# The order of the third norm's steps on ScalarE and VectorE in a two-layer decoder trunk

## The chip, the cores and the metric

The kernel runs on one core of a Trainium2 chip, as one launch. The metric is the device time of that launch in microseconds (us). The chip is trn2; the other cores are idle.

## The reference, cut to what matters

Two layers, each of three sub-layers with a norm ahead and a norm behind. The stretch of this document lies between the second and the third sub-layer:

```python
for l in range(DEPTH):                      # DEPTH 2, x is (1, 512, 1024) f32
    g = norm_g[l]
    ...
    x = x + rms_norm(memory_attention(rms_norm(x, g[2]), mem_n, x_wq[l], x_wkv[l], x_wo[l]), g[3])
    h = rms_norm(x, g[4])
    f = jnp.square(jax.nn.relu(h @ w_up[l])) @ w_down[l]
    x = x + rms_norm(f, g[5])
```

`memory_attention` ends with a product by `x_wo` (1024 x 1024). `w_up` is 1024 x 4096, `w_down` 4096 x 1024. `rms_norm` divides a row by the root of its mean square and multiplies by a gain.

## The kernel before, in words

The 512 tokens are four row tiles of 128 (t = 0 to 3). Activations are kept transposed, features in partitions (`hT`), weights come in blocks of 512 rows by 512 columns. Every float32 product is made of three matmuls: an operand is split in a high part (`w_hi`, `hT_hi`) and the rest (`w_lo`, `hT_lo`), and hi x hi, lo x hi and hi x lo are summed in PSUM (lines 546 to 548). The high part is written by ScalarE (`split_hi`, line 898, instruction at 905), the low one by VectorE (`split_lo`, line 1145, instruction at 1149), which waits for the high one.

There are two buffers for weight blocks. A block may be loaded when the block two before it has its low part, and its high part may be written when TensorE has done with the block two before it. The results of a job go to the PSUM banks `proj` 0 to 3, one for each tile, and a bank may be overwritten when it was read.

The four engines and SyncE each run a program of their own, written out in the order in which the instructions are to run, with semaphores between them. An instruction that waits holds all behind it on its engine.

Around the third norm TensorE does, in order:
- the job `wo1` (right half of the branch's columns), two blocks by four tiles in the order EARLY_PAIR (line 153), whose last tile is tile 3 of the second block. Behind tile 3 of the first block it transposes the normed row tile 0, behind tile 2 of the second the normed row tile 1 (`turn_normed`, matmuls at line 575)
- `first_up` (line 798), the job `up0`: first the tokens of row tiles 0 and 1 (256 columns) through the first block, tiles 0 to 3, then through the second block, tiles 0 to 3, with the transposes of the normed row tiles 2 and 3 behind its tiles 0 and 1; then the tokens of row tiles 2 and 3. Tile t of the first block waits until the bank t is released by VectorE's `gain` of row tile t (line 811). The first block waits for its `w_lo`, and so does the second.

ScalarE and VectorE follow two lists that are written out by hand, N3_ACT and N3_DVE (lines 105 and 106). A letter is a kind of step and a digit its row tile or weight block:
- e: on ScalarE the sum of squares of the branch's right half (`empty`, `branch_squares`, line 925); on VectorE the product of that half with the gain, out of PSUM (`gain`, line 1194), which waits for ScalarE's sum and releases the bank
- x: on VectorE the addition of the normed branch to the residual (`update`, line 1202), which waits for the root of e; on ScalarE the sum of squares of the new row tile (`sum_squares`, line 914)
- n: on VectorE the normed row tile (`norm`, line 1165), which waits for the root of x
- w: ScalarE's or VectorE's half of the split of weight block 0 or 1 of `up0`
- h: the high or low part of the transposed row tile (`turn_hi`, line 932; `turn_lo`, line 1210)

GpSimd (POOL) makes the roots, in the order of the e and x of N3_ACT: two instructions for e (`branch_root`, lines 1514 and 1517) and two for x (`root`, lines 1497 and 1500), and then sets `ys` to zero for the MLP (line 1590) when x of row tile 3 is done. SyncE issues the loads of the weight blocks.

```python
                for what, t in N3_DVE:
                    if what == "e":
                        gain(l, "e2", 1, t)
                    elif what == "x":
                        update(l, "e2", t)
                    elif what == "n":
                        norm(l, ("n3", t), xs[:, t])
                    elif what == "h":
                        turn_lo(l, ("n3", t), hT_hi, hT_lo, t)
                    else:
                        split_lo(l, HEAD_BLOCKS + t)
```

Of the kernel before, what the change touches and what calls it, by code (L numbers as in the profile page):

```python
# [97 lines left out]
def steps(text):  # L98

    return [(step[0], int(step[1])) for step in text.split()]  # L100
# [1 line left out]

N3_ACT = steps("e0 e1 x0 x1 w0 h0 e2 h1 x2 e3 w1 x3 h2 h3")
N3_DVE = steps("e0 x0 e1 x1 n0 n1 w0 h0 h1 e2 x2 e3 x3 w1 n2 n3 h2 h3")


def stats_order():
    order = [("n1", t) for t in range(T)]  # L110
    order += [("e1", t) for t in range(T)] + [("n2", t) for t in range(T)]
    order += [("e2" if what == "e" else "n3", t) for what, t in N3_ACT if what in "ex"]
    return order + [("e3", t) for t in range(T)]
# [126 lines left out]
def trunk(nc, x, mem, positions, norm_g, w_in, sgu_w, sgu_b, sgu_ln_g, sgu_ln_b, w_out,  # L240
          x_wq, x_wkv, x_wo, w_up, w_down, c_ident, c_logcount, c_upper, c_decay, c_inv, out):
    weights = {"w_in": w_in, "w_out": w_out, "x_wq": x_wq, "x_wkv": x_wkv, "x_wo": x_wo}
    with ExitStack() as ctx:
# [644 lines left out]
        def _(act):  # L888
# [196 lines left out]
            with act.Fori(0, DEPTH) as l:  # L1085
# [13 lines left out]

                for what, t in N3_ACT:  # L1100
                    if what == "e":
# [15 lines left out]
        def _(dve):  # L1117
# [332 lines left out]
            with dve.Fori(0, DEPTH) as l:  # L1450
# [15 lines left out]

                for what, t in N3_DVE:
                    if what == "e":
# [17 lines left out]
        def _(pool):  # L1486
# [15 lines left out]
            def branch_halves(l, links, e):  # L1502

                pool.wait_ge(half_summed, nth(half_summed, l, BRANCHED[e, T - 1] + 1))
                pool.sem_inc(waits_passed, 1)
                nc.gpsimd.tensor_scalar(half_mean[:], half_sum[:], EPS, None, ALU.add).then_inc(pool_link, 1)  # L1506
                pool.wait_ge(pool_link, nth(pool_link, l, next(links)))
                pool.sem_inc(waits_passed, 1)
# [37 lines left out]
            with pool.Fori(0, DEPTH) as l:  # L1546
# [34 lines left out]
                branch_halves(l, links, "e2")  # L1581
                for what, t in N3_ACT:
                    if what == "e":
# [36 lines left out]
```

## Time and profile before

| | |
|---|---|
| median of 3 runs | 1605.77 us |
| lowest and highest run | 1604.2 and 1606.79 us |
| span of the profiled execution, first to last instruction | 1603.6 us |
| mean granted clock of TensorE in it | 0.997 |
| PE busy | 1567.5 us, 98% |
| DVE busy | 698.4 us, 44% |
| ACT busy | 575.3 us, 36% |
| POOL busy | 172.9 us, 11% |

PE is TensorE (PEld its weight loads, which run beside its matmuls), DVE VectorE, ACT ScalarE, POOL GpSimd. The profile is of one execution; it gives its span, and no time of its own around it. Times in the timelines are counted from the start of that span. Layer 1 repeats layer 0 some 789 us later. A row of a timeline gives the start, the duration, the engine, the line, the instruction, what it writes and reads, and in brackets how long the engine had been idle and what ended that. A matmul's end is modelled, and the next matmul starts before it: a 256-column matmul is given 0.28 us and the next one follows 0.12 us after its start. The granted clock is a share of 2.4 GHz.

### The profile page before, as it was taken

What the parts mean: (1) busy time and instruction counts of PE and PEld (TensorE: products, weight loads), DVE (VectorE), ACT (ScalarE), POOL (GpSimd) and SP (SyncE); (2) the same over time, 40 slices, a digit from 0 to 9 for tenths busy, and PEclk for the clock granted to TensorE, in tenths of its full rate; (3) what the DMA queues carried; (4) which work ended last, traced back from release to release, by engine and by line L of the source; (5) the groups of instructions that cost most, each with busy time, mean ns of one, the idle gap of its engine ahead of it and who ended that gap; (6) DMA issues with size and microseconds to landing.
All of it is one profiled execution on the core that took longest, in us unless ns stands there. A gap on an engine that the chain in (4) does not pass through costs nothing.

```text
span 1603.6 us, 21583 instructions
## 1 busy us (share of the span) xinstructions
PE 1567.5 (98%) x8008; PEld 1325.3 (83%) x8008; DVE 698.4 (44%) x840; ACT 575.3 (36%) x870; POOL 172.9 (11%) x195
## 2 busy tenths in 40 slices
PE   5999999999999999999999999999999999999997
PEld 5978798888888888888888788988888988888886
DVE  5323256624464342434571233656246433434345
ACT  5335333534343231313352443335344322232232
POOL 2001620300110000000030017102001100000001
PEclk9999999999999999999999999999999999999999
DMA  6332122431123322233333122125202323323332
GB/s 240 115 96 79 60 87 73 144 119 53 54 79 105 105 85 99 96 125 107 109 124 112 59 86 90 56 82 181 79 27 79 106 79 105 99 84 105 126 110 79
DMA packets 79966, 156.40 MB, mean 98 GB/s; under 512 B 3584, under 2 KB 19712, under 8 KB 79872
## 3 DMA queue, kind: packets, MB, share of 16 engines
q1 hardware_dynamic: 78000, 149.98, 28.3%
q10 hardware_dynamic: 1440, 3.56, 0.6%
q0 software_dynamic: 432, 1.57, 0.3%
q8 instruction: 62, 1.02, 0.3%
q14 instruction: 32, 0.26, 0.1%
HBM read 153.01 MB, written 2.10 MB: 97 GB/s over the span
## 4 chain that ended last, share of the span: by engine, by line
PE 91%; DVE 3%; issue 2%; ACT 2%; DMA 1%; POOL 0%; DVEq 0%; ACTq 0%; POOLq 0%; SPq 0%
PE proj L546 27%; PE proj L548 27%; PE proj L547 27%; PE work L595 2%; PE work L575 2%; PE work L611 1%; PE work L603 1%; PE work L729 1%; PE work L708 1%; PE work L683 1%; ACT w_hi L905 1%; DVE w_lo L1149 1%; DMA w_raw<-in_x_wkv_dram 1%; ACT x_probs L992 0%; DVE x_top L1331 0%
## 5 line engine op out<-in xcount | busy, mean ns | idle before, releaser
L1149 DVE TENSOR_TENSOR w_lo<-w_raw,w_hi 128x2048 fp32r<-128x2048 f32 (+1 forms) x137 | 301.3, 2199 | 487.6 <-ACT w_hi L905 484.9
L905 ACT ACTIVATE w_hi<-w_raw 128x2048 fp32r<-128x2048 f32 (+1 forms) x137 | 250.0, 1825 | 490.0 <-PE proj L548 483.9
L546 PE MATMUL proj<-hT_hi,w_hi 128*128 128x512 f32 (+1 forms) x800 | 298.9, 374 | 4.5 <-DVE w_lo L1149 4.5
L548 PE MATMUL proj<-hT_hi,w_lo 128*128 128x512 f32 (+1 forms) x800 | 297.9, 372 | 0.0
L547 PE MATMUL proj<-hT_lo,w_hi 128*128 128x512 f32 (+1 forms) x800 | 297.8, 372 | 0.0
L546 PE MATMUL proj<-w_hi,hT_hi 128*128 128x512 f32 (+1 forms) x640 | 240.5, 376 | 1.3 <-DVE hT_lo L1210 1.3
L548 PE MATMUL proj<-w_hi,hT_lo 128*128 128x512 f32 (+1 forms) x640 | 232.6, 363 | 0.0
L547 PE MATMUL proj<-w_lo,hT_hi 128*128 128x512 f32 (+1 forms) x640 | 231.9, 362 | 0.0
L546 PE MATMUL proj<-w_hi,uT_hi 128*128 128x512 f32 x512 | 202.8, 396 | 0.0
L548 PE MATMUL proj<-w_hi,uT_lo 128*128 128x512 f32 x512 | 202.6, 396 | 0.0
L547 PE MATMUL proj<-w_lo,uT_hi 128*128 128x512 f32 x512 | 202.5, 396 | 0.0
L546 PEld LDWEIGHTS proj<-hT_hi,w_hi 128*128 128x128 f32 x800 | 150.7, 188 | 31.2 <-DVE w_lo L1149 4.9
L548 PEld LDWEIGHTS proj<-hT_hi,w_lo 128*128 128x128 f32 x800 | 150.7, 188 | 26.3
L547 PEld LDWEIGHTS proj<-hT_lo,w_hi 128*128 128x128 f32 x800 | 150.7, 188 | 26.1
L546 PEld LDWEIGHTS proj<-w_hi,hT_hi 128*128 128x128 f32 x640 | 120.6, 188 | 13.5 <-issue 1.7
L548 PEld LDWEIGHTS proj<-w_hi,hT_lo 128*128 128x128 f32 x640 | 120.1, 188 | 12.8
L547 PEld LDWEIGHTS proj<-w_lo,hT_hi 128*128 128x128 f32 x640 | 120.6, 188 | 11.5
L548 PEld LDWEIGHTS proj<-w_hi,uT_lo 128*128 128x128 f32 x512 | 96.2, 188 | 23.2
L547 PEld LDWEIGHTS proj<-w_lo,uT_hi 128*128 128x128 f32 x512 | 96.2, 188 | 23.0
L546 PEld LDWEIGHTS proj<-w_hi,uT_hi 128*128 128x128 f32 x512 | 96.2, 188 | 23.0
L1506 POOL TENSOR_SCALAR half_mean<-half_sum 128x4 f32<-128x4 f32 x6 | 1.4, 233 | 921.2 <-ACT half_squares L919 921.2
L1432 DVE TENSOR_TENSOR ys<-proj,ys 128x512 f32<-128x512 f32 x64 | 44.0, 690 | 66.2 <-PE proj L548 65.5
(156 smaller groups left out, 1677.5 us busy)
## 6 DMA issues: line engine op xcount, KB each, us to landing
w_raw<-in_w_up_dram SPq DMA_DIRECT2D x32, 1024.0 KB, 5.4
w_raw<-in_w_down_dram SPq DMA_DIRECT2D x32, 1024.0 KB, 5.0
w_raw<-in_w_in_dram SPq DMA_DIRECT2D x28, 768.0 KB, 4.4
w_raw<-in_x_wkv_dram SPq DMA_DIRECT2D x17, 1024.0 KB, 5.1
w_raw<-in_w_out_dram SPq DMA_DIRECT2D x8, 1024.0 KB, 5.3
w_raw<-in_x_wq_dram SPq DMA_DIRECT2D x8, 1024.0 KB, 5.0
w_raw<-in_x_wo_dram SPq DMA_DIRECT2D x8, 1024.0 KB, 5.0
gains<-in_norm_g_dram SPq DMA_DIRECT2D x13, 512.0 KB, 6.0
```

What stands on the lines that cost most here:

```text
L546: nc.tensor.matmul(dst, l_hi, r_hi, start=first, stop=False)
L547: nc.tensor.matmul(dst, l_hi, r_lo, start=False, stop=False)
L548: return nc.tensor.matmul(dst, l_lo, r_hi, start=False, stop=last)
L575: mm = nc.tensor.transpose(work[:, 2 * (n % 2) + half, k * P:(k + 1) * P], src[:, c * P:(c + 1) * P], ident[:])
L595: nc.tensor.matmul(work[:, u % 2, 0:n], qaT[lo:lo + HD, h // 2, t * P:(t + 1) * P], kaT[lo:lo + HD, h // 2, 0:n], start=True, stop=True).t ...
L603: mm = nc.tensor.transpose(work[:, 2, j * P:(j + 1) * P], probs[:, u % 2, j * P:(j + 1) * P], ident[:])
L611: mm = nc.tensor.matmul(work[:, 3, h * HD:(h + 1) * HD], probsT[:, u % 2, j * P:(j + 1) * P], va[:, j, h * HD:(h + 1) * HD], start=(j == 0 ...
L683: mm = nc.tensor.matmul(work[:, 2, h * HD:(h + 1) * HD], innerT[:, h], vc[:, c, h * HD:(h + 1) * HD], start=(c == 0), stop=True, skip_grou ...
L708: mm = nc.tensor.matmul(work[:, u % 2, i * MEM:(i + 1) * MEM], qxT[:, c, t * P:(t + 1) * P], kmT[:, c, :], start=(k == 0), stop=(k == 1))
L905: nc.scalar.activation(w_hi[:, slot, :, 0:cols], w_raw[:, slot, :, 0:cols], ACT.Copy).then_inc(w_hi_done, 1)
L1149: nc.vector.tensor_tensor(w_lo[:, slot, :, 0:cols], w_raw[:, slot, :, 0:cols], w_hi[:, slot, :, 0:cols].bitcast(F32), ALU.subtract).then_i ...
L1432: nc.vector.tensor_tensor(part_y, proj[:, t], part_y, ALU.add).then_inc(added, 1)
```

## The change

Two lists of steps get another order. In ScalarE's, w1 moves ahead of e3. In VectorE's, n2 and w1 move ahead of e3 and x3. GpSimd's order comes from the e and x of ScalarE's list, and those keep theirs.

```diff
-N3_ACT = steps("e0 e1 x0 x1 w0 h0 e2 h1 x2 e3 w1 x3 h2 h3")
-N3_DVE = steps("e0 x0 e1 x1 n0 n1 w0 h0 h1 e2 x2 e3 x3 w1 n2 n3 h2 h3")
+N3_ACT = steps("e0 e1 x0 x1 w0 h0 e2 h1 x2 w1 e3 x3 h2 h3")
+N3_DVE = steps("e0 x0 e1 x1 n0 n1 w0 h0 h1 e2 x2 n2 w1 e3 x3 n3 h2 h3")
```

## Rows read from the trace of the kernel before

**Rows 1.** The page, busy time by engine and the chain that ended last

```profile
PE 1567.5 (98%) x8008; PEld 1325.3 (83%) x8008; DVE 698.4 (44%) x840; ACT 575.3 (36%) x870; POOL 172.9 (11%) x195
...
PE 91%; DVE 3%; issue 2%; ACT 2%; DMA 1%; POOL 0%; DVEq 0%; ACTq 0%; POOLq 0%; SPq 0%
```

**Rows 2.** Who waited for whom on PE: us in total, times, longest

```profile
PE proj L546 <- DVE w_lo L1149: 7.4, 4, 2.8
```

**Rows 3.** Timeline of PE, layer 0: start, us, instruction, idle before

```profile
450.02 0.28 PE L546 MATMUL proj<-hT_hi,w_hi 128*128 128x256 f32 x1
...
453.86 0.39 PE L546 MATMUL proj<-hT_hi,w_hi 128*128 128x256 f32 x1 [2.24 <-DVE w_lo L1149]
...
455.39 1.04 PE L575 MATMUL work<-ident,hs 128*128 128x128 f32 x8
...
457.69 1.04 PE L575 MATMUL work<-ident,hs 128*128 128x128 f32 x8
458.48 0.36 PE L546 MATMUL proj<-hT_hi,w_hi 128*128 128x256 f32 x1
...
461.43 0.28 PE L546 MATMUL proj<-hT_hi,w_hi 128*128 128x256 f32 x1
```

**Rows 4.** Timeline of ACT, the same stretch

```profile
447.13 1.06 ACT L914 ACTIVATE squares<-xs 128x1024 bf16<-128x1024 f32 x1 [3.19 <-DVE xs L1202]
...
448.18 0.58 ACT L925 ACTIVATE squares<-proj 128x512 bf16<-128x512 f32 x1
448.66 0.19 ACT L925 ACTIVATION_READ_ACCUMULATOR squares<-proj 128x1 f32 x1
448.75 1.91 ACT L905 ACTIVATE w_hi<-w_raw 128x2048 fp32r<-128x2048 f32 x1
```

**Rows 5.** Timeline of DVE, the same stretch

```profile
445.81 1.28 DVE L1202 SCALAR_TENSOR_TENSOR xs<-ys,rstd,xs 128x1024 f32<-128x1024 f32 x1
448.88 0.69 DVE L1194 TENSOR_TENSOR ys<-proj,gains 128x512 f32<-128x512 f32 x1 [1.79 <-ACT squares L925]
450.31 1.29 DVE L1202 SCALAR_TENSOR_TENSOR xs<-ys,rstd,xs 128x1024 f32<-128x1024 f32 x1 [0.74 <-POOL rstd L1517]
451.52 2.29 DVE L1149 TENSOR_TENSOR w_lo<-w_raw,w_hi 128x2048 fp32r<-128x2048 f32 x1
453.72 1.28 DVE L1165 SCALAR_TENSOR_TENSOR hs<-xs,rstd,gains 128x1024 f32<-128x1024 f32 x1
455.44 1.29 DVE L1165 SCALAR_TENSOR_TENSOR hs<-xs,rstd,gains 128x1024 f32<-128x1024 f32 x1 [0.44 <-POOL rstd L1500]
...
458.96 1.29 DVE L1210 TENSOR_TENSOR hT_lo<-work,hT_hi 128x512 fp32r<-128x512 f32 x2 [1.01 <-ACT hT_hi L932]
```

**Rows 6.** Timeline of POOL, the same stretch

```profile
448.84 0.55 POOL L1500 TENSOR_TENSOR rstd<-meansq,minus_half 128x1 f32<-128x1 f32 x1 [0.18 <-POOL meansq L1497]
449.36 0.19 POOL L1514 TENSOR_TENSOR meansq<-sumsq,half_mean 128x1 f32<-128x1 f32 x1
...
452.98 0.88 POOL L1497 TENSOR_SCALAR meansq<-sumsq 128x1 f32<-128x1 f32 x1 [2.70 <-ACT squares L914]
454.04 1.37 POOL L1500 TENSOR_TENSOR rstd<-meansq,minus_half 128x1 f32<-128x1 f32 x1 [0.18 <-POOL meansq L1497]
```

**Rows 7.** Timeline of PE, layer 1, the same place

```profile
1242.99 0.39 PE L546 MATMUL proj<-hT_hi,w_hi 128*128 128x256 f32 x1 [2.28 <-DVE w_lo L1149]
```

**Rows 8.** Timeline of PE at the start of layer 1

```profile
815.62 0.58 PE L546 MATMUL proj<-memT_hi,w_hi 128*128 128x256 f32 x1 [2.78 <-DVE w_lo L1149]
...
820.91 1.39 PE L575 MATMUL work<-ident,hs 128*128 128x128 f32 x8
822.06 0.37 PE L546 MATMUL proj<-memT_hi,w_hi 128*128 128x256 f32 x1
```

**Rows 9.** Windows: stretch; busy PE, PEld, DVE, ACT, POOL; PEclk, DMA, GB/s

```profile
453.90:461.40 7.50, 7.50 (x64) 7.50 (x65) 4.89 (x6) 2.18 (x4) 4.85 (x2) 1.00 0.43 141
815.60:821.00 5.40, 5.38 (x25) 5.38 (x26) 3.97 (x3) 1.62 (x3) 4.68 (x6) 0.50 0.56 197
```

## The prediction

> **What bounds the kernel now.** I read the page first: PE is busy for 1567.5 of the 1603.6 us of the span and makes 91% of the chain that ended last [rows 1]. Only time in which PE stands still, or runs slowly, can change the total. Then the waits of PE: its largest wait inside the layers is for VectorE's `w_lo`, 7.4 us in four waits [rows 2]. Three of them matter here: 2.24 us at the first block of the MLP of layer 0 [rows 3], 2.28 us at the same place of layer 1 [rows 7], both in the stretch that the change reorders, and 2.78 us at the start of layer 1, which it leaves alone [rows 8].
>
> The timelines show why PE waits there. PE finishes the last tile of wo1 and starts the first block of up0, half of the tokens, tiles 0 to 3. Tile 3 starts at 450.02, after its PSUM bank has been released by the gain of row tile 3 (e3 of VectorE, 448.88 + 0.69 = 449.57) [rows 3, 5]. So e3 is in time by 0.45 us. Then PE needs the second weight block (w1). ScalarE's half of it runs at 448.75, directly behind x2 and e3 [rows 4]; VectorE's half runs at 451.52, behind e3 and x3, and ends at 453.81, and PE goes on at 453.86 [rows 3, 5]. In this stretch two things must reach PE: e3 first, w1 1.4 us later (12 matmuls at 0.12 us, tile 3).
>
> **The change, part by part.** No instruction is added or removed. The time comes from the new order.
>
> *ScalarE.* w1 may not start before the last tile of wo1 has been read, and no more may e3, since both wait for that tile. It was done by 445.7 (tile 3 of the next block starts at 450.02, three tiles of 12 matmuls at 0.12 us ahead of it), well before x2 ended. So w1 takes e3's place at 448.18, only 0.57 us earlier, and ends at 448.18 + 1.91 = 450.09. e3 starts about 1.82 us behind w1's start, at 450.00, and its sum is read by 450.67 (448.85 - 448.18 = 0.67 later) [rows 4].
>
> *VectorE.* n2 now stands ahead of w1. Its root is ready at 448.84 + 0.55 = 449.39 [rows 6], and an operation follows its root by 0.03, so n2 runs at 449.42. The next instruction of the queue follows such an operation after 1.21 (450.31 to 451.52): w1 at 450.63. It ends at 452.92, 0.89 earlier than before. The gain e3 follows 2.20 behind the start of w1 (451.52 to 453.72), at 452.83, and ends at 453.52 [rows 5]. Before, it ended at 449.57.
>
> *PE.* Tile 3 of the first block is queued in front of everything that w1 releases. It now waits for e3 until 453.57, 3.55 us past its old start. By the trace's way of counting (the idle 2.24 began at 451.62, one tile of 1.44 after the end that it will have now, 450.18) the new wait reads 3.39 us. Tile 3 then takes the 1.53 of a tile after a stop (453.86 to 455.39), so the second block starts at 455.10 instead of 453.86, and w1 has long been there. Since that block now does not start from a standstill, it saves 0.1. **Sum: 1.14 us per layer, 2.3 us for the two.**
>
> *The root of e3.* It would start at 450.86 on POOL. The nearest row is the root of n3 of tile 3, whose first part, begun beside VectorE's w1, took 0.88 instead of 0.19 and ended at 453.86 as w1 ended [rows 6]. So I let e3's root start its second part after 452.97, and end by 453.70. x3 then starts at 453.73; bounds: 453.62 if POOL were free (the gain's own pace), 453.73 if not. It makes a tenth.
>
> *The last norm.* From the start of x2 to the end of its root takes 449.39 - 445.81 = 3.58 [rows 5, 6]. From 453.73 that is 457.31, and n3 runs from 457.34 to 458.63. PE wants it for the transposes behind the second tile of the second block: before at 457.69, now 1.14 later, at 458.83 [rows 3]. It is in time, by some 0.1 us after the signal's way. The half that follows starts at 462.57 and needs the low half of tile 3, which came 2.56 after those transposes began (457.69 to 460.25) [rows 3, 5]: 461.4, in time.
>
> *What else moves.* The load that waits for w1 starts 0.9 earlier; ScalarE can use it only when PE has done with w1, a whole half of the tokens later (past 461.43 [rows 3]): nothing, and if that cover were gone it would be a gain. POOL's clearing of `ys` starts about 2 us later, and the down blocks that need it come far behind: nothing. No queue of SP is reordered.
>
> *The clock.* After the wait of 2.78 us PE ran at a granted clock of 0.50 (1.2 of 2.4 GHz) [rows 8, 9]; after that of 2.24 us it ran at 1.00 [rows 3, 9]. The new waits of 3.39 us are longer than either. The price from rows: 24 matmuls of this form took 5.29 us (815.62 to 820.91) where 24 took 2.95 (458.48 to 461.43), and eight transposes 1.15 where others took 0.79 [rows 3, 8]: 2.34 + 0.36 = 2.7 us for one fall. Bounds for the two waits: 0 and 5.4. The nearest row by length is the one that fell, which speaks for a fall at both; but I have one fall only, and a fall that comes late costs less of PE's work. I take half of it, 2.7 for both.
> The Trainium skill (TensorE: Matmul & The Clock Gate, Why this matters for your kernels) warns that an idle gap between bursts of matmuls throws TensorE back to 1.2 GHz. By that rule alone both falls are paid in full, 2.3 + 5.4 = 7.7 us. The 2.78 us wait of the trace agrees, those of 2.24 and 2.28 do not.
>
> **Sum.** 2.3 + 2.7 = 5.0 us over the profiled execution, whose span is 1603.6: 1608.6. The median of the runs, 1605.77, lies 2.2 above that span, and the runs spread over 2.6 us, about the price of one fall. If the 2.2 lie outside the span, the new time is 1610.8; if they are falls at these very waits in other executions, they are in the 5.0 already, and it is 1608.6. Between them I take **1609.5**, 3.7 us or 0.23% slower. A difference under 0.2% (3.2 us) is about what a measurement cannot tell from none.
>
> **The rivals.**
> *The clock holds as often as before.* Only the longer wait is left: 1605.77 + 2.3 = 1608.1, not measurably slower. For it: two of three waits kept the clock. Against it: the one that fell is the nearest in length. It decides as soon as fewer than one fall is added over the two layers (0.9 us of them are enough to pass 3.2). Chance 0.36.
> *The bank does not hold PE.* If tile 3's bank were free at 450.02, PE would meet w1 0.89 earlier in each layer: 1605.77 - 1.8 = 1604.0. The gain would have to end 3.5 us earlier than it can behind w1 and n2. Chance 0.04.
> *The last norm is late.* If the root of n3 of tile 3 meets VectorE's work again, as in the rows (0.88 and 1.37 for 0.19 and 0.55), it comes 1.51 later, of which 0.1 is covered: 2.8 more for both layers, 1605.77 + 5.1 = 1610.9. Against it: VectorE's queue then holds nothing ahead of that norm. Chance 0.06.
> *It doesn't do what it says.* w1 cannot pass ahead of PE's last tile, and if VectorE's order came out as it was, nothing moves: 1605.8. Chance 0.02.
>
> **How the numbers follow.** Forecast case 0.52. It lies only 0.5 us over the bound, so I give 0.42 of it to slower and 0.10 to same. The first rival gives 0.32 to same, 0.03 to slower and 0.01 to faster, the second is split evenly, the third is slower, the fourth same. That makes slower 0.51, same 0.46, faster 0.03. The range runs from below the clock rival (1608.1 less a run's scatter of 1.3) to 1613.5 less 1, where both falls are paid nearly in full: 1606.8 to 1612.5.
>
> **What would show it.** Right: PE's tile 3 of the first block waits for the gain in both layers, 3.4 us instead of 2.2 for w_lo; w_lo ends 0.9 earlier; the second block starts 1.1 to 1.2 later; no wait before the last transposes; a granted clock of 0.50 behind at least one of the two waits. Wrong: the wait of PE still named after w_lo, or shorter than 2.2; clock 1.00 in both places with a time over 1609; a wait before the transposes of tile 3.

## The result and the profile after

The changed kernel takes 1608.68 us (median of 20 runs, 1606.7 to 1611.85), the kernel before 1605.78 us (20 runs, 1604.14 to 1607.58). The ratio is 1.002, with a 95% interval of 1.0014 to 1.0026: slower by about 2.9 us or 0.18%, just under the bound of 0.2% (3.2 us). The forecast was 1609.5, and it gave 0.51 to a time over that bound and 0.46 to one within it.

The profiled execution of the changed kernel took 1610.53 us, and its span is 1608.7 us, 5.1 over that of the kernel before; so 1.8 us lie outside its span.

The waits of PE, where one row has become two (us in total, times, longest; before in [rows 2]):

```profile
PE proj L546 <- DVE ys L1194: 6.8, 2, 3.4
PE proj L546 <- DVE w_lo L1149: 5.0, 2, 2.8
```

The bank of tile 3 is a new wait of 6.8 us in two equal parts. The wait for `w_lo` has lost the two parts that it had in this stretch; the 5.0 us that are left are the wait at the start of layer 1 (2.82) and one of 2.15 at the start of the program, where the kernel before waits 0.15. The change does not touch either place. PE's timeline of layer 0, which answers to [rows 3], and the same place of layer 1, which answers to [rows 7]:

```profile
456.03 0.38 PE L546 MATMUL proj<-hT_hi,w_hi 128*128 128x256 f32 x1 [3.41 <-DVE ys L1194]
...
457.57 0.40 PE L546 MATMUL proj<-hT_hi,w_hi 128*128 128x256 f32 x1
...
460.12 1.47 PE L575 MATMUL work<-ident,hs 128*128 128x128 f32 x8
461.34 0.36 PE L546 MATMUL proj<-hT_hi,w_hi 128*128 128x256 f32 x1
```

```profile
1245.12 0.38 PE L546 MATMUL proj<-hT_hi,w_hi 128*128 128x256 f32 x1 [3.41 <-DVE ys L1194]
```

The wait ends at 456.03 by VectorE's `ys`, the gain e3. Twelve matmuls later, at 457.57, the second block starts with no wait at all, but its matmuls are given 0.40 us where [rows 3] have 0.28, and the eight transposes at 460.12 take 1.22 us until the next matmul instead of 0.79. ScalarE, VectorE and POOL in the same stretch (before in [rows 4], [rows 5] and [rows 6]; all starts are shifted by 2.46 against those rows, as the start of x2, 448.27 for 445.81, shows):

```profile
450.65 1.90 ACT L905 ACTIVATE w_hi<-w_raw 128x2048 fp32r<-128x2048 f32 x1
452.45 0.57 ACT L925 ACTIVATE squares<-proj 128x512 bf16<-128x512 f32 x1
```

```profile
448.27 1.29 DVE L1202 SCALAR_TENSOR_TENSOR xs<-ys,rstd,xs 128x1024 f32<-128x1024 f32 x1
451.89 1.28 DVE L1165 SCALAR_TENSOR_TENSOR hs<-xs,rstd,gains 128x1024 f32<-128x1024 f32 x1 [2.34 <-POOL rstd L1500]
453.10 2.28 DVE L1149 TENSOR_TENSOR w_lo<-w_raw,w_hi 128x2048 fp32r<-128x2048 f32 x1
455.30 0.68 DVE L1194 TENSOR_TENSOR ys<-proj,gains 128x512 f32<-128x512 f32 x1
456.19 1.28 DVE L1202 SCALAR_TENSOR_TENSOR xs<-ys,rstd,xs 128x1024 f32<-128x1024 f32 x1 [0.21 <-POOL rstd L1517]
459.82 1.28 DVE L1165 SCALAR_TENSOR_TENSOR hs<-xs,rstd,gains 128x1024 f32<-128x1024 f32 x1 [2.34 <-POOL rstd L1500]
```

```profile
453.29 2.14 POOL L1514 TENSOR_TENSOR meansq<-sumsq,half_mean 128x1 f32<-128x1 f32 x1 [1.43 <-ACT squares L925]
455.61 0.55 POOL L1517 TENSOR_TENSOR rstd<-meansq,minus_half 128x1 f32<-128x1 f32 x1 [0.18 <-POOL meansq L1514]
```

VectorE stands idle for 2.34 us, runs n2 and w_lo, and only then the gain that PE waits for. POOL's first instruction for the root of e3 takes 2.14 us instead of 0.19: it ends at 455.43, when `w_lo` has ended (455.38).

The granted clock (stretch; busy PE, PEld, DVE, ACT, POOL; PEclk; DMA), first of the changed kernel, then one stretch of the kernel before:

```profile
20.60:24.10 3.50, 3.50 (x16) 3.50 (x17) 0.00 (x0) 0.00 (x0) 0.00 (x0) 0.51 1.03 370
31.00:34.20 3.20, 3.20 (x17) 3.20 (x16) 2.63 (x3) 1.69 (x3) 2.92 (x3) 0.50 0.77 253
456.00:457.50 1.50, 1.47 (x12) 1.47 (x13) 1.28 (x1) 0.00 (x0) 0.16 (x1) 1.00 0.51 97
457.60:460.90 3.30, 3.30 (x18) 3.30 (x17) 1.08 (x1) 1.06 (x2) 1.86 (x3) 0.50 0.74 269
820.00:824.00 4.00, 3.20 (x27) 3.21 (x28) 2.54 (x3) 2.39 (x3) 3.46 (x5) 1.00 0.38 119
1246.10:1249.40 3.30, 3.30 (x17) 3.30 (x17) 0.96 (x2) 1.15 (x2) 1.29 (x3) 0.50 0.84 288
```

```profile
31.00:34.20 3.20, 3.20 (x31) 3.20 (x30) 2.76 (x3) 2.49 (x7) 2.65 (x3) 1.00 0.82 316
```

Behind each of the two long waits PE ran at 0.50 (1.2 GHz) for 3.4 us. The shift of 2.46 was made long ahead of the first instruction that the change moves. The clock was at 0.50 from 20.6 to 24.1 us and from 31 to 34.2 as well, which it was not in the profile before. When PE goes on with the second weight block, at 30.16 for 29.23, the shift is 0.93; in the stretch at 31 us PE did 17 matmuls where it did 31 before, 14 x 0.12 = 1.7 us, about the rest. That is no effect of the change.

With the start of the first block of up0 as zero, the timelines of PE give this for the two layers (the last column is the start of the second half of the tokens):

| | wait seen ahead of tile 3 | second block | second half |
|---|---|---|---|
| before | none | 8.15, 8.19 | 15.72, 15.78 |
| changed | 3.41, 3.41 | 9.43, 9.88 | 18.46, 18.42 |

So the stretch is 2.7 us longer in each layer, 5.4 in all. The 2.5 of the start go on top, and the fall of the clock at the start of layer 1 [rows 8, 9], which this execution did not have, comes off: 5.4 + 2.5 - 2.7 = 5.2, against 5.1 between the spans. The start and the start of layer 1 differ from one execution to the next, so the 5.1 is no better measure of the change than the medians are; the 2.7 for each stretch is its effect in this execution.

### The profile page after: what moved, and what is told of

Read it like the earlier page. It is cut to its first block, busy times and chain, and to the rows that moved or that the text cites. A ratio compares the mean times of both kernels' runs of the same rounds, so it can differ in the third digit from the quotient of the medians.

```text
span 1608.7 us, 21581 instructions
## 1 busy us (share of the span) xinstructions
PE 1567.8 (97%) x8008; PEld 1325.5 (82%) x8008; DVE 698.3 (43%) x840; ACT 575.3 (36%) x870; POOL 174.3 (11%) x195
## 4 chain that ended last, share of the span: by engine, by line
PE 91%; DVE 3%; issue 2%; ACT 2%; DMA 1%; POOL 0%; DVEq 0%; ACTq 0%; SPq 0%; POOLq 0%
PE proj L546 27%; PE proj L548 27%; PE proj L547 27%; PE work L595 2%; PE work L575 2%; PE work L611 1%; PE work L603 1%; PE work L729 1%; PE work L708 1%; PE work L683 1%; ACT w_hi L905 1%; DVE w_lo L1149 1%; DMA w_raw<-in_x_wkv_dram 1%; ACT x_probs L992 0%; DVE x_top L1331 0%
```

## The experiments

Each ran 10 or 11 times beside 32 or 33 runs of the kernel before on the same chip (median 1605.10 for the first four, 1605.21 for the last four).

| | median, us | ratio to before, interval | wait ahead of tile 3 | second block | second half | clock below 1.00 in the stretch |
|---|---|---|---|---|---|---|
| act_only | 1606.84 | 1.0009, 0.9999 to 1.0019 | 1.29 | 9.65 | 17.22 | none |
| dve_only | 1608.87 | 1.0026, 1.0017 to 1.0035 | 3.49 | 10.43, 9.51 | 18.5 | both layers |
| w1_alone | 1606.74 | 1.0007, 0.9998 to 1.0016 | 2.92 | 10.11, 8.93 | 17.72, 17.96 | both layers |
| after_busy | 1605.65 | 1.0005, 0.9996 to 1.0014 | 1.03 | 9.44 | 16.94 | none |
| e3_first | 1603.53 | 0.9983, 0.9974 to 0.9993 | none | 7.37 | 16.00 | none |
| e3_first_late | 1602.56 | 0.9981, 0.9972 to 0.999 | none | 7.36 | 15.36, 15.33 | none |
| before_busy2 | 1603.38 | 0.9983, 0.9973 to 0.9992 | none | 8.19 | 15.79 | none |
| best | 1602.63 | 0.9979, 0.997 to 0.9989 | none | 7.36 | 15.34 | none |

The times of the last columns are worked out as in the table above (one number where the layers agree within 0.03). The last column is read from one profiled execution of each kernel.

Two more measures are used below. The first is the mean granted clock of every execution, averaged over the runs of a kernel. At 1605 us, 3.4 us at half the clock lower it by 0.0011. (In every profile it also falls behind the last matmul, by 0.0011 to 0.0019 of the mean, where it costs nothing.)

| | mean granted clock | runs |
|---|---|---|
| before, beside the first four | 0.9964 | 33 |
| before, beside the last four | 0.9960 | 32 |
| changed | 0.9946 | 20 |
| act_only | 0.9972 | 11 |
| dve_only | 0.9944 | 11 |
| w1_alone | 0.9957 | 11 |
| after_busy | 0.9965 | 11 |
| e3_first | 0.9972 | 11 |
| e3_first_late | 0.9972 | 11 |
| before_busy2 | 0.9984 | 11 |
| best | 0.9982 | 10 |

Each mean scatters by some 0.0002 to 0.0003. The second measure is the start of layer 1, where no list was changed and only before_busy2 and best add matmuls. It is the time in the profile from the second half of the tokens in layer 0 to the first block of up0 in layer 1:

| | clock at the start of layer 1 | us |
|---|---|---|
| before | 0.50 for 6.8 us | 773.37 |
| act_only, dve_only, w1_alone, after_busy, e3_first_late | 0.50 for 3.4 us | 771.95 to 772.39 |
| changed, e3_first, before_busy2, best | 1.00 | 770.63 to 770.83 |

```profile
814.80:821.60 6.80, 5.97 (x28) 5.98 (x29) 5.34 (x4) 2.42 (x3) 6.08 (x6) 0.50 0.45 157
816.40:819.80 3.40, 3.40 (x19) 3.40 (x18) 2.50 (x3) 1.15 (x2) 3.05 (x4) 0.50 0.68 234
814.00:822.00 8.00, 7.43 (x64) 7.23 (x63) 6.63 (x4) 5.50 (x9) 7.22 (x6) 1.00 0.37 134
```

The rows are of the kernel before, of after_busy and of before_busy2. A fall of the clock there costs 1.1 to 1.8 us or 2.6 to 2.7, by how long it lasts, and it comes in six of the eight profiles in which the wait ahead of it (2.35 to 2.88 us) is not filled.

### Which list costs: act_only and dve_only

```diff
 # act_only, against the kernel before
-N3_ACT = steps("e0 e1 x0 x1 w0 h0 e2 h1 x2 e3 w1 x3 h2 h3")
+N3_ACT = steps("e0 e1 x0 x1 w0 h0 e2 h1 x2 w1 e3 x3 h2 h3")
```

> ScalarE's list as changed (w1 ahead of e3), VectorE's as before. Theory (the time comes from when VectorE's gain e3 releases the bank of tile 3 and when its w_lo comes): the sum of e3 is ready only at 450.67, so the gain ends at 451.39 instead of 449.57 and tile 3 waits 1.3 us for it; x3 follows at 451.81, w_lo at 453.02 to 455.31, and PE waits 2.2 us more. The second block starts 1.5 us later in each layer: +3.0 us, and what the clock adds. Rival (the new order on ScalarE is harmless, only VectorE's order matters): no wait for the bank, the time within 0.5 us of before.

```profile
451.16 0.38 PE L546 MATMUL proj<-hT_hi,w_hi 128*128 128x256 f32 x1 [1.29 <-DVE ys L1194]
...
455.05 0.39 PE L546 MATMUL proj<-hT_hi,w_hi 128*128 128x256 f32 x1 [2.20 <-DVE w_lo L1149]
```

Both waits stand where the theory put them, 1.29 us for the gain and 2.20 for `w_lo`, and the second block starts 1.5 us later (9.65 for 8.15). The time is 1.7 us over before, of 3.0 expected, and the interval touches 1. In the profile the stretches are 1.4 to 1.5 us longer in each layer, and a shorter fall at the start of layer 1 takes 1.4 of it back. The rival falls by the first wait: ScalarE's order alone delays the bank.

```diff
 # dve_only, against the kernel before
-N3_DVE = steps("e0 x0 e1 x1 n0 n1 w0 h0 h1 e2 x2 e3 x3 w1 n2 n3 h2 h3")
+N3_DVE = steps("e0 x0 e1 x1 n0 n1 w0 h0 h1 e2 x2 n2 w1 e3 x3 n3 h2 h3")
```

> VectorE's list as changed (n2 and w1 ahead of e3 and x3), ScalarE's as before. Theory: w1's high half is ready at 450.66 against 450.09 in the changed kernel, and n2 ends at 450.70 anyway, so w_lo starts within 0.1 us of where it does in the changed kernel. PE waits 3.4 to 3.5 us for the gain of e3 in each layer, as in the changed kernel, and the time is that of the changed kernel within 0.5 us. Rival (ScalarE's order is what costs): the time of before.

```profile
452.62 0.39 PE L546 MATMUL proj<-hT_hi,w_hi 128*128 128x256 f32 x1 [3.49 <-DVE ys L1194]
```

One wait of 3.49 us and 1608.87 us: the changed kernel, though ScalarE's list is the old one. VectorE's list alone makes the whole loss, and ScalarE's half adds nothing to it; beside VectorE's old list it would cost something by itself. The halves don't add up, since both delay one and the same gain.

### What n2 costs: w1_alone

```diff
-N3_DVE = steps("e0 x0 e1 x1 n0 n1 w0 h0 h1 e2 x2 n2 w1 e3 x3 n3 h2 h3")
+N3_DVE = steps("e0 x0 e1 x1 n0 n1 w0 h0 h1 e2 x2 w1 e3 x3 n2 n3 h2 h3")
```

> The change without moving n2: VectorE runs w1 e3 x3 n2 n3. Theory: w_lo starts at 450.12 instead of 450.63, the gain ends at 453.01 instead of 453.52, PE waits 2.9 us by the trace's count instead of 3.4, and the second block starts 0.6 us later than before in each layer instead of 1.14. So n2's place costs 0.5 us of the 1.14 in each layer, w1's place the rest: about 1.0 us under the changed kernel. Rival (n2's place is harmless because VectorE would have stood idle): the wait is 3.4 us and the time that of the changed kernel.

```profile
452.19 0.58 PE L546 MATMUL proj<-hT_hi,w_hi 128*128 128x256 f32 x1 [2.92 <-DVE ys L1194]
```

The wait is 2.92 us, half a microsecond under that of the changed kernel, as the theory had it. The first matmul behind it has 0.58 us: the clock had already fallen. The median is 1.9 us under the changed kernel's, of 1.0 expected, and 1.3 when each is held against the runs of the kernel before beside it (+1.6 and +2.9). The direction is that of the theory, but the intervals of the two ratios overlap, so the gain in time is not shown; the shorter wait is.

### What the clock costs: after_busy

Matmuls are added to the changed kernel that nobody reads:

```diff
+            def keep_busy(hi, n):
+                for _ in range(n):
+                    nc.tensor.matmul(work[:, 0, 0:256], hi[:, 0, 0:P], hi[:, 0, 0:256], start=True, stop=True)
...
                             if half == 0 and kb == 0:
+                                if t == 3:
+                                    keep_busy(hT_hi, 20)
                                 pe.wait_ge(gained, nth(gained, l, GAINED["e2", 1, t] + 1))
```

> The changed kernel, with 20 more matmuls of 256 columns on PE ahead of its wait for the bank of tile 3, into a free PSUM bank, whose result nobody reads. They fill 2.4 of the 3.4 us. Theory of the clock (in the changed kernel each of the two waits is followed by a stretch at a granted clock of 0.50 that costs some 1.5 us): the clock stays at 1.00 behind both waits, the second block still starts 1.14 us later than before, and the median is 2 to 3 us under the changed kernel's. Rival (the clock is not touched by what PE does in the wait, or the falls cost nothing): the time of the changed kernel, or more by the matmuls added.

The timeline of PE, and the clock behind the wait in both layers:

```profile
449.08 2.56 PE L801 MATMUL work<-hT_hi 128*128 128x256 f32 x20
452.67 0.39 PE L546 MATMUL proj<-hT_hi,w_hi 128*128 128x256 f32 x1 [1.03 <-DVE ys L1201]
```

```profile
452.70:462.00 9.30, 9.30 (x79) 9.30 (x80) 5.05 (x6) 3.33 (x6) 4.30 (x4) 1.00 0.36 114
1241.00:1250.00 9.00, 8.25 (x70) 8.25 (x71) 5.75 (x8) 3.33 (x6) 4.91 (x5) 1.00 0.36 117
```

This is the clean separation. The wait still ends late (tile 3 starts 7.91 us after the first block, 7.89 in the changed kernel), but 20 matmuls have filled 2.4 us of it, and the clock stays at 1.00 in both layers. The second half starts at 16.94 instead of 18.46 and 18.42: **the wait itself costs 1.2 us in each layer, the fall of the clock another 1.5.** In the median the changed kernel is 2.9 us over the kernel before beside it, and this one 0.55 us: the added matmuls give back some 2.35 us of the 3.0 that two falls make, with an interval over a microsecond wide on either side. The mean granted clock says the same more sharply: 0.9946 in the changed kernel and 0.9965 here, and two falls of 3.4 us make 0.0021. So most executions of the changed kernel have both falls. Work was added to PE, and the kernel is faster.

Does the kernel before lose time to the clock at its own two waits of 2.24 and 2.28 us, in executions other than the profiled one? The waits alone should make after_busy 2.4 us slower than before, and its median is 0.55 slower, which would leave 1.85 us for such falls. That is not shown. The interval of the ratio reaches from 0.6 us faster to 2.2 slower. The start of layer 1 is not the same in the two profiles: there the clock was low for 6.8 us before and for 3.4 here, and the stretch is 1.2 us shorter. And falls worth 1.85 us would lower the mean granted clock of the kernel before by some 0.0013 against this run, while it is 0.9964 and 0.9960 against 0.9965. What is shown is that the clock falls more often in some executions of the kernel before than in others (means from 0.995 to 0.998; beside this run, the 13 executions at 0.996 or less have a median 1.8 us over that of the other 20). At which waits stays open.

### The bank first, then the split: e3_first and e3_first_late

```diff
 # e3_first, against the kernel before
-N3_DVE = steps("e0 x0 e1 x1 n0 n1 w0 h0 h1 e2 x2 e3 x3 w1 n2 n3 h2 h3")
+N3_DVE = steps("e0 x0 e1 x1 n0 n1 w0 h0 h1 e2 x2 e3 n2 w1 x3 n3 h2 h3")
 # e3_first_late has this as well
-                late_slots = ((1, 0), (1, 1))
+                late_slots = ((1, 0), (1, 2))
```

> Only VectorE's list is changed against the kernel before: e3 n2 w1 x3 n3, so that the gain that releases the bank of tile 3 comes first and w1 next. Theory: the bank is released at 449.57 as before and tile 3 does not wait; w_lo runs from 450.88 to 453.17 and the second block starts 7.5 us after the first instead of 8.15. But x3 now follows w_lo at 453.08, n3 comes at 456.7 to 458.0, and the transposes of row tile 3, wanted at 457.05, wait 0.9 us: the second half starts 16.1 to 16.2 us after the first block instead of 15.7, the time is 0 to 1 us over before. Rival (w_lo is all that PE waits for): 15.1 us and about 1.3 us faster.

PE and VectorE of e3_first:

```profile
452.88 0.39 PE L546 MATMUL proj<-hT_hi,w_hi 128*128 128x256 f32 x1 [1.46 <-DVE w_lo L1149]
...
457.70 1.09 PE L575 MATMUL work<-ident,hs 128*128 128x128 f32 x8 [0.81 <-DVE hs L1165]
```

```profile
448.73 0.69 DVE L1194 TENSOR_TENSOR ys<-proj,gains 128x512 f32<-128x512 f32 x1 [1.79 <-ACT squares L925]
449.34 1.28 DVE L1165 SCALAR_TENSOR_TENSOR hs<-xs,rstd,gains 128x1024 f32<-128x1024 f32 x1
450.54 2.29 DVE L1149 TENSOR_TENSOR w_lo<-w_raw,w_hi 128x2048 fp32r<-128x2048 f32 x1
452.75 1.28 DVE L1202 SCALAR_TENSOR_TENSOR xs<-ys,rstd,xs 128x1024 f32<-128x1024 f32 x1
456.36 1.28 DVE L1165 SCALAR_TENSOR_TENSOR hs<-xs,rstd,gains 128x1024 f32<-128x1024 f32 x1 [2.34 <-POOL rstd L1500]
```

The gain comes first at 448.73, tile 3 does not wait, and `w_lo` ends 0.8 us sooner than before, counted from the first block. PE's wait for it is 1.46 us instead of 2.24. The price is the one expected: the norm of row tile 3 comes late, and the transposes wait 0.81 us for it. The second half starts 0.25 us later than before. By that sum the kernel should have been 0 to 1 us slower, and it is 1.7 us **faster** than before (0.9983). The expectation of the time failed, since it left the clock out: the mean granted clock is 0.9972 for 0.9960 before, so fewer falls were paid. Where they are saved is not shown. A wait of 2.24 us in one piece has become two of 1.46 and 0.81, and the kernel before may fall there in other executions; but no profile shows a fall behind its waits of 2.24 and 2.28. What the two profiles do show is the start of layer 1, which this change leaves alone: it is 2.5 us shorter, because the clock did not fall there, and that is more than the whole 2.2 us between the spans.

> As e3_first, with PE's transposes of row tile 3 one tile later, behind tile 2 of the second block. Theory: no wait before them; the second half starts 15.4 us after the first block (its last low half comes 2.6 us after the transposes begin), 0.3 us earlier than before in each layer; PE's one wait for w_lo is 1.6 us instead of 2.24, and the clock falls there less often. 0.7 us under before, and up to 2 us with the clock. Rival (the shorter wait changes nothing of the clock): 0.7 us, not to be told from before.

```profile
453.37 0.39 PE L546 MATMUL proj<-hT_hi,w_hi 128*128 128x256 f32 x1 [1.44 <-DVE w_lo L1149]
...
461.37 0.35 PE L546 MATMUL proj<-hT_hi,w_hi 128*128 128x256 f32 x1 [0.23 <-DVE hT_lo L1210]
```

The transposes don't wait, and the second half starts at 15.35, 0.4 us earlier than before in each layer. A wait of 0.23 us for the last low half of the activations has come in their place. 1602.56 us, 2.6 us under the kernel before, of 0.7 expected by the stretches alone. The mean granted clock is higher (0.9972 for 0.9960), which in size makes up for the rest; at which waits it fell less is as open as for e3_first.

### Only the clock: before_busy2, and both together: best

The kernel before with the same helper, and no other change; `best` is e3_first_late with 7 in place of 12:

```diff
+                        if half == 0 and kb == 1:
+                            keep_busy(hT_hi, 12)
                         if half == 0:
                             pe.wait_ge(w_lo_done, nth(w_lo_done, l, b + 1))
...
+                            if name == "km0" and kb == 1 and t == 0:
+                                keep_busy(memT_hi, 18)
                             if t == 0:
                                 pe.wait_ge(w_lo_done, nth(w_lo_done, l, b + 1))
```

> The kernel before, with matmuls that nobody reads in PE's waits for w_lo: 12 of 256 columns (1.4 us) ahead of the second block of up0 in each layer, 18 (2.1 us) ahead of the second block of km0 at the start of each layer. Theory: all else stays at its time, but the clock no longer falls at these places, which in the kernel before it does in some executions: 1 to 2.5 us under before, and a smaller spread. Rival (the clock of the kernel before costs nothing at its waits of 2.2 us): no difference, or slower by a few tenths where a matmul added delays the next one.

```profile
PE proj L546 <- DVE w_lo L1158: 2.2, 3, 0.8
```

No step was moved: the second half starts at 15.79 as before, and of the 7.4 us of waiting [rows 2] 2.2 are left to see. Yet the kernel is 1.8 us faster than before (0.9983), and the mean granted clock is 0.9984 for 0.9960. So falls of the clock do cost the kernel before about that much on the mean of its executions. The run does not say at which waits, for it fills four at once: the two in the stretch of the change, and that of `km0` at the start of the program and of layer 1. In the profiles the start of layer 1 alone is 2.6 us shorter (770.77 for 773.37), more than the 1.6 us between the two spans, so this run is no second measure of the two waits that the change replaces. A run with the 12 matmuls alone would have been one. The lowest and the highest run are 2.5 us apart, of 4.0 before (of 11 and of 32 runs).

> e3_first_late together with the matmuls that nobody reads: 7 ahead of the second block of up0 (its wait is 1.6 us there), 18 ahead of that of km0. Theory: 0.7 us under before_busy2 by the shorter wait, 1.5 to 3 us under the kernel before in all, and 4.5 to 6 us under the changed kernel. Rival: the same as before.

```profile
PE proj L546 <- DVE w_lo L1158: 1.8, 3, 0.6
PE proj L546 <- DVE hT_lo L1219: 1.8, 4, 0.7
```

1602.63 us, 2.6 us under before and 6 us under the changed kernel. It doesn't beat e3_first_late (1602.56): the 0.7 us under before_busy2 came (0.75), but the matmuls added give nothing beyond the shorter waits that can be measured here. Part of the reason is in the profile: at the start of the program the 18 matmuls run from 27.96 to 30.12 us, while the `w_lo` that PE would have waited for was done at 28.76. So they fill the wait and hold PE for another 1.4 us. The best version is therefore e3_first_late, which is as fast without added work. It beats both kernels.

## Why the prediction was right, and where its reasons were not

**The wait for the bank.** Forecast: VectorE's gain moves behind n2 and w1, PE waits 3.39 us by the trace's count, in both layers. Measured: 3.41 and 3.41. The pieces stand too: n2 0.03 behind its root, w_lo 1.21 behind n2, the gain 2.20 behind w_lo (451.89, 453.10, 455.30).

**The second block.** Forecast: it starts at 455.10, 1.24 us later, and what follows it 1.14 later. In the run without the fall of the clock it is 1.27 (9.44 for 8.15 and 8.19), and the second half 1.2. So 2.4 us for the two layers, of 2.3.

**The root of e3** was delayed to the end of w_lo, as forecast from one row (2.14 for 0.19); VectorE stood idle for 0.21 us for it ahead of x3, which started where forecast (456.19 less the shift is 453.73). **The last norm** was in time: PE's transposes of row tile 3 are not in the list of waits, in after_busy neither, where the clock does not help them.

**The clock.** Forecast: between 0 and 5.4 us for the two waits, 2.7 taken, a fall at both likely but at half the price of the row. Measured in the profile: a fall at both, 1.5 us each, 3.0. The sum was right in size; the reason given, one fall or falls that come late, only in part: both waits had their fall, and each was cheaper than that of [rows 9] because the clock was low for 3.4 us and not for 6.8. The Trainium skill's rule (TensorE: Matmul & The Clock Gate, Why this matters for your kernels), that an idle gap throws TensorE back to 1.2 GHz, is borne out at both waits of 3.4. At waits of 1.5 us or less, and at those of 2.20 to 2.28 us in this stretch, these profiles show no fall; behind the one of 2.15 us at the start of the program the changed kernel's does (the row of 31 us).

**The step from the profile to the median** is the part that the runs settle least. Against the median the forecast added 3.7 us: 2.3 for the waits and 1.4 for the clock, taken between two readings of the 2.2 us between span and median. The runs say that 1.8 to 1.9 us lie outside the span of every execution, which speaks for the larger reading, 1610.8. What was measured is 2.9 us, from 2.2 to 4.2 by the interval. Less the 2.3 of the waits that leaves about 0.5 us for the clock, net, and anything from 0 to 1.9; the 1.4 of the forecast lies within it. The mean granted clock speaks for more: it is lower by 0.0014 to 0.0018 than in the kernel before, and at the price of 1.5 us for 0.0011 that is an estimated 1.9 to 2.5 us. These two measures do not meet, and the runs of the kernel before whose clock is on record are not those beside the changed kernel, so the net size of the clock stays open. One thing that makes it smaller than two falls is seen in the profiles: the start of layer 1, where this execution had no fall and that of the kernel before had one for 2.7 us. Whether most executions differ so is not known.

**Luck.** The profiled execution came out at 5.1 us over the one before, of 5.0 forecast, but in it the 2.5 us of the start and the 2.7 of the start of layer 1, which have nothing to do with the change, cancel. The 5.4 of the two stretches is the number to hold against the 5.0. That the median lies 0.8 us from the forecast rests on a value taken between two readings, and not on knowing how often the clock falls.

**The rivals.** I gave the larger chance to a slowdown beyond 0.2% by falls of the clock that are added. The time does not decide between that and the first rival, that the clock holds as often as before: 1608.1 is 0.6 us from the median, the forecast 0.8, and the median stayed under the bound, as that rival had it. Its reason fails by the traces: the clock fell at both waits, and the mean granted clock is lower than in the kernel before (0.9946 for 0.9964 and 0.9960). The other two sums fell by the waits: tile 3 waited in every profile where the gain stood behind w_lo, and the last norm was in time. The high half of w1 could indeed start only 0.57 us earlier on ScalarE, which is why there was little to win.

## What to carry to other kernels

Before a step is moved ahead in a hand-written order, look for what else the displaced step releases: here it freed a PSUM bank that TensorE needed 1.4 us before the weights that were made earlier. To cut a wait of TensorE of 2 to 3.5 us in pieces, or to fill it with matmuls that nobody reads, can be worth more than the wait, since a fall of the clock behind it cost another 1.1 to 2.7 us here; such matmuls alone, in four waits, gave 0.17%. Where the wait is shorter in some executions they delay the work behind it, by 1.4 us in one place here. And a median over many executions holds falls that a single profile need not show, so a forecast made from one profile must ask for both kernels how often they fall.

## What was not expected of the hardware

How long the clock stays low differs: behind the waits of 3.41 us it was low for 3.4 us, at the start of layer 1 in the kernel before for 6.8 us after a shorter wait of 2.78 [rows 8, 9]. Nor does the length of a wait alone decide: at the start of layer 1 the changed kernel waits 2.8 us (the longest in its row for `w_lo` above), the same as before, and the row of 820 to 824 us shows no fall there, while after_busy waits 2.35 us there and the clock falls behind it (its row above). So this one place costs nothing extra, 1.1 to 1.8 us or 2.6 to 2.7 us, from one profile to the next. The start of the program scatters in the same way, and moved the whole profile by 2.5 us.
